# Six short router operations made ahead of two 128x960 one-hots on the vector engine

**Profile.** One profiled execution on the slowest core, in us unless ns is written; L12 is line 12 of the kernel. 1 busy time (PEld: TensorE's weight loads), 2 busy tenths in 40 slices (PEclk: granted clock), 3 DMA queues, 4 the chain that ended last, 5 costly groups with the idle time before them and its releaser, 6 DMA issues.

```text
span 740.8 us, 12144 instructions
## 1 busy us (share of the span) xinstructions
PE 712.8 (96%) x4448; PEld 615.3 (83%) x4449; DVE 421.8 (57%) x733; ACT 325.0 (44%) x599; POOL 138.0 (19%) x174
## 2 busy tenths in 40 slices
PE   5999999999999988999999999999999999889996
PEld 4987787788788848889998988999999999848885
DVE  5867986894764587524443243444445444567664
ACT  6608659672412235414433233344444433475243
POOL 4465204142001021000000000000000000035320
PEclk9999999999999999999999999999999999999998
DMA  9909924402315188968997597799999999363302
GB/s 309 294 2 327 270 64 156 171 1 77 123 54 231 78 289 296 324 237 321 354 361 260 207 328 241 283 336 337 352 373 329 328 335 362 138 213 114 109 35 85
DMA packets 78162, 168.59 MB, mean 228 GB/s; under 512 B 7581, under 2 KB 19305, under 8 KB 78122
## 3 DMA queue, kind: packets, MB, share of 16 engines
q1 hardware_dynamic: 70128, 141.53, 54.2%
q0 software_dynamic: 4448, 14.62, 6.3%
q10 hardware_dynamic: 3546, 11.91, 4.1%
HBM read 143.99 MB, written 24.05 MB: 227 GB/s over the span
## 4 chain that ended last, share of the span: by engine, by line
PE 91%; DVE 3%; ACT 2%; issue 1%; DMA 1%; POOL 0%; ACTq 0%; POOLq 0%; DVEq 0%
PE bank L770 34%; PE bank L1008 33%; PE bank L1017 4%; PE bank L1019 4%; PE bank L1018 4%; PE bank L758 4%; PE bank L750 2%; PE bank L986 2%; PE bank L919 1%; PE bank L1029 1%; PE bank L1026 1%; DMA regT<-y_scratch,slots 1%; DVE regX_r L1640 1%; PE bank L742 1%; ACT regN L1297 0%
## 5 line engine op out<-in xcount | busy, mean ns | idle before, releaser
L770 PE MATMUL bank<-ring_r,regT_r 128*128 128x512 f32 (+1 forms) x648 | 162.1, 385 | 0.0
L770 PEld LDWEIGHTS bank<-ring_r,regT_r 128*128 128x128 f32 x648 | 117.8, 188 | 24.7 <-issue 2.0
L1008 PE MATMUL bank<-regT,ring 128*128 128x128 f32 (+1 forms) x1024 | 123.7, 282 | 2.5 <-issue 1.6
L1008 PEld LDWEIGHTS bank<-regT,ring 128*128 128x128 f32 x1024 | 121.7, 192 | 4.9 <-issue 4.7
L1008 PE MATMUL bank<-regN,ring 128*128 128x128 f32 (+1 forms) x1024 | 123.2, 281 | 0.3 <-issue 0.3
L1008 PEld LDWEIGHTS bank<-regN,ring 128*128 128x128 f32 x1024 | 122.1, 192 | 1.4 <-issue 0.7
L668 POOL DMA_INDIRECT regT<-n_scratch,idsi x15 | 13.8, 918 | 293.0 <-PEq L975 203.4
L770 PE MATMUL bank<-regT_r,ring_r 128*128 128x256 f32 (+1 forms) x256 | 65.1, 344 | 2.3 <-POOL ring_r L633 2.3
L1855 DVE TENSOR_TENSOR regR<-regR,bank 128x256 f32<-128x256 f32 x32 | 13.5, 421 | 86.8 <-ACT regR L1348 86.5
L1348 ACT ACTIVATE regR<-bank 128x320 f32<-128x320 f32 x32 | 13.8, 431 | 90.2 <-PE bank L1008 90.2
L770 PEld LDWEIGHTS bank<-regT_r,ring_r 128*128 128x128 f32 x256 | 45.4, 195 | 7.6 <-DVE h_r L1522 2.4
(11 more groups left out here) (333 smaller groups left out, 1231.1 us busy)
## 6 DMA issues: line engine op xcount, KB each, us to landing
ring<-in_w_exp_down SPq DMA_DIRECT2D x16, 2048.0 KB, 15.8
ring<-in_w_exp_gate SPq DMA_DIRECT2D x16, 2048.0 KB, 9.3
ring<-in_w_exp_up SPq DMA_DIRECT2D x16, 2048.0 KB, 16.6
ring<-in_w_in SPq DMA_DIRECT2D x3, 2048.0 KB, 12.0
y_scratch<-zeros SPq DMA_DIRECT2D x4, 1408.0 KB, 12.3
y_scratch<-regN ACTq DMA_DIRECT2D x11, 384.0 KB
h<-in_x_sample SPq DMA_DIRECT2D x8, 512.0 KB, 9.7
y_scratch<-zeros SPq DMA_DIRECT2D x4, 1024.0 KB, 11.3
```

Of the source, the lines that this page charges most:

```text
L770: q = nc.tensor.matmul(out, a[i], b[j], start=(k == n == 0), stop=(k == len(terms) - 1 and n == 2))
L1008: q = nc.tensor.matmul(bank[b][:, col:col + n], slot3(s)[:, k, f * P:(f + 1) * P], moe["xT", par][:, k, 0:n], start=(k == 0), stop=(k == K ...
```

**Timings so far.**

- median of 3 runs: 743.4 us (742.77 to 744.03)
- the profiled execution: 742.91 us, its span 740.8 us
- PE busy: 712.8 us, 96% of the span
- DVE busy: 421.8 us, 57%
- ACT busy: 325.0 us, 44%
- POOL busy: 138.0 us, 19%
- chain of work that ended last: PE 91%, DVE 3%, ACT 2%, issue 1%, DMA 1%

**Task.**

```python
g_prob = softmax(t @ w_rg + b_rg);  g_top, g_idx = top_k(g_prob, 1)           # 4 groups
e_logits = (t @ w_re + b_re)[group g_idx]                                     # 4 experts in it
e_top, e_idx = top_k(softmax(e_logits), 2)
weights = g_top * (e_top / sum(e_top));  expert_id = g_idx * 4 + e_idx
for e in range(16):
    hdn = silu(t @ w1[e]) * (t @ w3[e])
    out = out + gate[:, e:e + 1] * (hdn @ w2[e])
```

**Change tried.** On DVE, the two one-hots of the other experts are issued behind six short operations (choices by tile, `rankm`, `rank`, the count table with its semaphore, `nexp`) instead of ahead of them. Nothing is added or left out.

```diff
             V.tensor_copy(idsi2[:, 0:1], idsf[0:CAP2, 1, 0:1]).then_inc(first_ids, 1)
-            for a in range(2):
-                V.tensor_tensor(place_of[a], iota[:].unsqueeze(1).to_broadcast([P, NT, CAP]),
-                                place[a].unsqueeze(2).to_broadcast([P, NT, CAP]), ALU.is_equal).then_inc(onehot_ready, 1)
             link(V.tensor_tensor(o4(chose), ecand, in_group, ALU.mult))
             link(V.scalar_tensor_tensor(out=pick, in0=ranks, scalar=1.0, in1=chose, op0=ALU.add, op1=ALU.mult))
             post(V.tensor_scalar(rankm[:, 0:NE, :], pick.rearrange("p i e -> p e i"), -1.0, None, ALU.add))
             link(V.tensor_copy(rank, ranks))
             V.tensor_copy(table[:, T_COUNT:T_COUNT + NE], ps("rank")[:, NT * NE:(NT + 1) * NE]).then_inc(counted, 1)
             V.tensor_copy(nexp, ps("rank")[:, NT * NE:(NT + 1) * NE]).then_inc(dve_drained, 1)
+            for a in range(2):
+                V.tensor_tensor(place_of[a], iota[:].unsqueeze(1).to_broadcast([P, NT, CAP]),
+                                place[a].unsqueeze(2).to_broadcast([P, NT, CAP]), ALU.is_equal).then_inc(onehot_ready, 1)
 
             dve.wait_ge(ids_full, 1)
```

**Forecast.** Expert 0's gather was taken to bound the first expert round. Half a microsecond of later lists vanishes in PE's idle time; a likely 0.9 us gather delay gave an expected +0.7 us, forecast 744.0 us, between 742.5 and 745.4.

**After the run.** Run time stayed within half a per cent, down by 0.15%.

The changed kernel took 742.13 us (median of 20 runs, 741.12 to 743.38), the kernel before 743.4 us (20 runs beside them, 741.41 to 745.73): a ratio of 0.9985, 95% interval 0.9978 to 0.9992, so 0.6 to 1.6 us faster, 1.1 us in the middle. The forecast was 744.0 us, between 742.5 and 745.4.

A forecast was written before the change was run, and what follows sets the result against it.

The forecast's parts named there:

- PE's idle 1.36 us: PE's wait for expert 0's gather ahead of the transposes at 278.91; the half-microsecond delay was to fall into it.
- a first use: POOL's first gather: if its 2.56 us issue is the length of a first use, nothing changes; held less likely.
- the one that priced the hold: POOL's first gather: 0.3 us free, blocked to 275.3, then 1.0 us; ends near 276.25 instead of 275.32, about 0.9 us later.
- The way to the other side: POOL's first gather done in 0.95 us beside short operations, before one-hots hold it; rows over 1 us earlier, 742.5 us.
- half a microsecond later: PE takes up the one-hots about 0.5 us later, as do the other experts' lists; absorbed by PE's idle 1.36 us.
- the counts come 2.2 us earlier: DVE's counts come 2.2 us earlier, but nobody waits: PE reads them after the transposes; no gain.
- The +0.7 us: Whole kernel: expected slowdown, holding it likelier that the one-hots delay POOL's gather and everything behind by about 0.9 us.

**Why the prediction missed.**

The prediction said 744.0 us, 0.6 us slower, and the kernel became 1.1 us faster (0.6 to 1.6; ratio 0.9985, 0.9978 to 0.9992).

**The main cause of the outcome.** Expert 0's gather was issued in 1.25 us instead of 2.56 us, because no one-hot is running on DVE any longer when POOL takes it up. The rows landed earlier, PE's idle 1.36 us ahead of the transposes closed, and the first expert round started 0.68 us earlier, counted from the last cast of expert 0's list of token numbers. That the one-hots are the cause of the long issue is shown by moving them: with one of them put back so that it started 0.22 us ahead of the gather, the issue took 2.06 us and PE waited 0.40 us for the rows again; with idle operations in front of the one-hots, in place of the six short ones, it took 1.29 us; with the one-hots in their old place and only the clearing of banks moved, 2.56 us again. These 0.68 us are what the traces show of the 1.1 us.

**What was right.** It took the first gather for what bounds this stretch, and the 2.56 us for a hold by the one-hots rather than for a first use. The one-hots do hold POOL up.

**The step that failed** is the one that priced the hold: that both one-hots, running right after the gather's start, would leave it 0.3 us of free time and then block it to their end, so that it ended 0.9 us later. A gather that had begun with no one-hot running was not held. In the changed kernel it began 0.23 us ahead of the first one-hot, ran beside it for 1.02 us and was done in 1.25 us, so that it ended 1.3 us earlier instead; the one-hot took 1.15 us as always (1.14 before). What counted for this gather, in all eight kernels, was whether a one-hot was running when POOL took it up. The way to the other side that the prediction named, at 742.5 us, has the right outcome and was given as the less likely one. Its mechanism is not quite what was seen: POOL did not get through in 0.95 us before the one-hots could hold it, but ran beside one.

The Trainium skill, "SBUF — State Buffer", section "Who interferes with whom", states that a DVE instruction with two SBUF inputs contends with a GpSimd instruction that reads SBUF, that the port pair which they share is an exclusive lock, and that the order of issue decides who blocks. The traces agree in that the order decides: expert 0's gather, taken up during a one-hot, ended 1.1 to 1.3 us behind the one-hot, or behind the second of two that ran back to back, and taken up 0.23 us ahead of one it was not delayed. They do not show a lock in that second case: the one-hot that started behind the gather ran its 1.15 us beside it. The same section reports that in a probe `tensor_tensor` did not stall a DMA; here it stalled the issue of an indirect gather by 1.31 us.

**What else it said.** That the lists of the other experts would come half a microsecond later and that this would fall into PE's idle time: PE took up the one-hots for them 0.49 us later (3.51 us behind the last cast of expert 0's list instead of 3.02 us), and since the gather now lands early, it is this path that sets the transposes. It left no gap, so the later lists cap the gain. That the counts come 2.2 us earlier and that nobody waits for them: they came 2.1 us earlier, which is also what the two one-hots take in the trace of before (271.82 to 273.95). The traces bear out that nobody waits: in before they were written at 275.22, and PE asks for them only behind the embedding product that ends at 277.54. With the counts 1.5 us later than in before (idle operations ahead of the one-hots), the issue was as short, and with only the second one-hot moved, which leaves the counts 1.1 us later than the change does, the transposes started as early (6.12 us). What it did not see: of the 1.03 us that the transposes gained, 0.35 us were given back between ACT's last copy of the transposed rows and the first round. They are not due to the clearing of the banks: with the memsets early, the round started 9.08 us behind that cast instead of 8.98 us. The +0.7 us that it expected would be 744.1 us and not 744.0; that changes nothing.

**What stays open.** The traces account for 0.68 us; the measured 1.1 us has an interval that begins at 0.6, so the rest need not exist, and no run gives it a cause. The times of the other kernels (0.9987 to 1.0002 of before, each within about 0.001) do not tell them apart; where the first round starts in the trace does, by one execution of each. What the 0.35 us are is not shown either. And in executions in which the first round begins at the lower TensorE clock, its first 64 matmuls take 9.03 us instead of 7.40 us; how often either kernel's runs do so is not on record, so a part of the measured difference could come from there.

**What to carry to other kernels.**

Ahead of a software gather that the next stage waits for, keep long two-input vector operations from starting in the microsecond between the gather's last input and its issue (1.0 us here); here short operations could fill that time, and the long ones could start once the gather had begun. Look at the issue time of the same instruction elsewhere in the trace: here 2.56 us beside 0.95 us was a hold, and the operation that ran when it started was the one to move. When a wait is closed, look for the next path behind it, since here both the later lists and a longer step between ACT's last copy and the round took back a part.

**What the runs showed of the hardware.**

The hold depends on the order within a few tenths of a microsecond. The same gather took 2.56 us with both one-hots ahead of the short operations, 2.06 us with the first put back over its start, 1.49 us with only the second moved and 1.25 us with both moved; the one-hots had 1.26, 0.94, 0.19 and 0 us still to run when POOL took it up or right behind that. Two cases show that who begins first is not the whole rule. With idle operations ahead of the one-hots, POOL took up its next, short gather at 274.81, 0.06 us before the first one-hot ended and 0.03 us behind the start of the second, and was not held (0.88 us), while the second one-hot took 1.22 us instead of 1.16. In the kernel before, the first gather came 0.20 us before the end of the first one-hot and 0.12 us ahead of the second, and was held through the second. What decides such cases was not tried.

The span of a single profile misleads here. The stretch from 281 to 285 us in the kernel with the first one-hot put back over the start of the gather, and in the kernel before. Behind the length stand busy us (and instructions) of PE, of its weight loads, of DVE, ACT and POOL; the last three columns are the granted clock, the DMA share and GB/s:

```profile
281.00:285.00 4.00, 4.00 (x22) 4.00 (x23) 3.45 (x20) 1.04 (x3) 1.59 (x2) 0.57 0.67 175
```

```profile
281.00:285.00 4.00, 3.58 (x32) 3.59 (x33) 3.45 (x20) 1.60 (x3) 1.79 (x2) 1.00 0.44 158
```

In four of the eight profiled executions the first round began mostly at the lower clock of 1.2 GHz (mean 0.57 to 0.64 over these 4 us), and its first 64 matmuls took 9.03 us instead of 7.40 us. That is 1.63 us in one stage, more than the whole effect, so the chain up to the start of the round was compared and not the spans. PE's idle time right in front of the round does not tell the two kinds apart: 0.84 to 1.32 us in the four, 0.84 to 1.21 us in the others.
